# Last experts with their column halves in neighbouring column groups, step sizes with stationary weights, gate bias as two rows in one pass

### Which function is being tuned?

```python
def token_mixer(h, ...):
    proj = h @ w_in                      # 4608 columns, 48 step sizes (dt), 2048 gate columns
    u_f, z, xbc, dt_raw, gate_logits = jnp.split(proj, [i1, i2, i3, i4], axis=-1)
    ...
    dt_f = jax.nn.softplus(dt_raw[:, :, 0] + dt_bias[0])
    ...
    g = jax.nn.sigmoid(gate_logits.reshape(bn, length, N_BRANCH, D_MODEL) + b_gate)
    merged = g[:, :, 0] * f_branch + g[:, :, 1] * s_branch
    return merged @ w_out, h_f, h_b

def expert_choice_ffn(h, w_router, w_e_gate, w_e_up, w_e_down):
    cap = EC_FACTOR * length // N_EXPERTS            # 32 tokens for each of 16 experts
    aff = jax.nn.softmax((h @ w_router).astype(jnp.float32), axis=-1)
    top_aff, top_idx = lax.top_k(jnp.swapaxes(aff, 1, 2), cap)
    xe = jax.vmap(lambda hb, ib: hb[ib])(h, top_idx)
    hid = jax.nn.silu(jnp.einsum('becd,edf->becf', xe, w_e_gate)) * jnp.einsum('becd,edf->becf', xe, w_e_up)
    ye = jnp.einsum('becf,efd->becd', hid, w_e_down) * top_aff[..., None]
    return scatter_add(top_idx, ye)                  # back to the 256 tokens
```

### What was edited?

Five things, in order of the diff.

- The pieces of the last experts lie in the ring expert by expert, and `product` uses them one by one: for each block of rows, the two halves of 512 columns of the same expert go to neighbouring column groups (group k for the first half, group k+1 for the second) in two banks. So the second half of an expert's hidden rows stands 32 rows further, and the down product and the final sum take this into account: the shares matrix is also made with its groups of 32 shifted (`SWR`, `SWRT`; GpSimd shifts it).
- The transposes of the shares matrix and their copies are moved from the end of the choice into the gate product of the first group, after its second expert; the spread of the last norm's gain goes behind the first up product, and ScalarE copies it in place of VectorE.
- The step sizes: the weights (48 columns) are stationary and the 512 tokens move, even blocks into rows 0 to 47 and odd blocks into rows 64 to 111. VectorE copies both to SBUF (before it cuts the tokens), and 8 small products with the identity turn and sum them.
- The gates' bias is cut in a high and a low row by GpSimd (12 small operations ahead of time), and one fp32r pass with two rows of ones adds it, where before one row went in as float32.
- Semaphores and buffers that go with these.

```diff
@@ -321,10 +321,9 @@
         for m in "gud":
-            for e0 in (4 * g, 4 * g + 2):
+            for e in range(4 * g, 4 * g + 4):
                 for h in range(2):
-                    for e in (e0, e0 + 1):
-                        W.add((2, e, m, h), cols(last_experts[m][0, e], 0, k0=512 * h, k=4, width=D), "pe", k=4, width=D)
+                    W.add((2, e, m, h), cols(last_experts[m][0, e], 0, k0=512 * h, k=4, width=D), "pe", k=4, width=D)
     end2 = len(W.rows)
@@ -3023,6 +3022,8 @@
     dt_negated, dt_exped, dt_made = S.new("dt_negated", "dve"), S.new("dt_exped", "act"), S.new("dt_made", "dve")
+    dt_kept, dt_turned = S.new("dt_kept", "dve"), S.new("dt_turned", "pe")
+    dt_rows = XWs[1][:, 0:512]
     sums_made, sums_taken = S.new("sums_made", "pe"), S.new("sums_taken", "dve")
@@ -3061,6 +3062,13 @@
                 last.then_inc(used.sem if i == 3 else conv_made.sem, 1)
+                if i == 0:
+                    pe.wait_ge(*dt_kept(1))
+                    for c in allc:
+                        for row in (0, 64):
+                            last = mm(bank(7)[:, c * 48:c * 48 + 48], dt_rows[:, c * P:(c + 1) * P],
+                                      ident[:, row:row + 48], row == 0, row == 64)
+                    last.then_inc(dt_turned.sem, 1)
                 return
@@ -3096,9 +3104,9 @@
         pe.wait_ge(*landed(n))
-        for c in allc:
-            for k in range(8):
-                last = mm(bank(7)[:, c * 48:c * 48 + 48], HT[:, k, c * P:(c + 1) * P], w[:, k, 0:48], k == 0, k == 7)
+        for k in range(8):
+            row = 64 * (k % 2)
+            last = mm(bank(7)[row:row + 48, :], w[:, k, 0:48], HT[:, k, :], k < 2, k > 5, skip_group_check=True)
         last.then_inc(used.sem, 1)
@@ -3181,13 +3189,19 @@
+        dve.memset(dt_rows, 0.0).then_inc(dt_kept.sem, 1)
         dve.wait_ge(*cw_turned(0))
         dve.tensor_copy(cw, bank(6)[:, 0:80]).then_inc(cw_taken.sem, 1)
+        dve.wait_ge(*consumed(W.at["dt", 0]))
+        dve.wait_ge(*dt_kept(0))
+        for row in (0, 64):
+            last = dve.tensor_copy(dt_rows[row:row + 48, :], bank(7)[row:row + 48, :])
+        last.then_inc(dt_kept.sem, 1)
         for q in range(4):
...
         dve.wait_ge(*ssd_in(2))
-        dve.wait_ge(*consumed(W.at["dt", 0]))
+        dve.wait_ge(*dt_turned(0))
         vs.settle(dve.tensor_tensor(v4(DT), v4(bank(7)[:, 0:192]), dtb.unsqueeze(1).to_broadcast([P, 4, 48]), ALU.add))
@@ -3416,7 +3430,11 @@
     sn, junk = room("ssd_norm", 1536, 14336), room("junk", 1536, 15872, mybir.dt.bfloat16)
-    dft, bgt = room("dft", 1280, 16640), room("gate_bias", 2 * D, 17920, parts=1)
+    dft, bgt = room("dft", 1280, 16640), room("gate_bias", 2 * D, 17920, parts=2)
+    bias_high, bias_parts = tile("bias_high", 512, SQ0, F32R, parts=2), room("bias_parts", 2 * D, 17920, F32R, parts=2)
+    bias_taken = tile("bias_taken", 512, SQ0, parts=2)
+    one_rows, below = tile("one_rows", P, CP0, F32R, parts=2), column(16, 1)
+    bias_made = S.new("bias_made", "pool")
     SB = chunked(room("SB", 2 * D, 10240), 2)
@@ -3475,7 +3493,18 @@
         pool.dma_start(dft, I["consts"][:, C_DL:C_DL + 1280]).then_inc(dft_in.sem, 16)
-        pool.dma_start(bgt, to_row(I["b_gate_2"][0].rearrange("a b -> (a b)"))).then_inc(bgt_in.sem, 16)
+        pool.dma_start(bgt, to_row(I["b_gate_2"][0].rearrange("a b -> (a b)")).to_broadcast([2, 2 * D])).then_inc(bgt_in.sem, 16)
+        pool.tensor_copy(one_rows, ones[0:2, :]).then_inc(bias_made.sem, 1)
+        pool.tensor_scalar(below[0:2, :], ident[0:2, 1:2], -1.0, None, ALU.mult).then_inc(bias_made.sem, 1)
+        pool.wait_ge(*bgt_in(0))
+        for n in range(4):
+            sl = slice(512 * n, 512 * n + 512)
+            pool.wait_ge(*bias_made(3 * n + 1))
+            pool.tensor_copy(bias_high, bgt[:, sl]).then_inc(bias_made.sem, 1)
+            pool.wait_ge(*bias_made(3 * n + 2))
+            pool.tensor_scalar(bias_taken, bias_high.bitcast(F32), below[0:2, :], None, ALU.mult).then_inc(bias_made.sem, 1)
+            pool.wait_ge(*bias_made(3 * n + 3))
+            pool.tensor_tensor(bias_parts[:, sl], bgt[:, sl], bias_taken, ALU.add).then_inc(bias_made.sem, 1)
@@ -3499,7 +3528,7 @@
             for b in outs:
-                mm(b, ones[0:1, :], bgt[:, n * 512:n * 512 + 512], True, False)
+                mm(b, one_rows, bias_parts[:, n * 512:n * 512 + 512], True, False)
             for q in range(4):
@@ -3551,7 +3580,7 @@
                 last.then_inc(used.sem if c else four_made.sem, 1)
-        pe.wait_ge(*bgt_in(0))
+        pe.wait_ge(*bias_made(13))
         gate(0)
@@ -3774,6 +3804,8 @@
     SW = X[:, 2, :].rearrange("p (c e s) -> p c e s", c=2, e=16)
+    SWR = X[:, 3, :].rearrange("p (c e s) -> p c e s", c=2, e=16)
+    SWRT = chunked(room("SWRT", 1024, 16640), 4)
     m16 = room("m16", 528, 17664)
@@ -3798,6 +3831,10 @@
         pool.dma_start(chunked(rw, 8)[:, :, 0:16], I["w_router_2"][0].rearrange("(c p) e -> p c e", p=P)).then_inc(rw_in.sem, 16)
+        pool.wait_ge(*sw_made(1))
+        by_group = lambda a: a.rearrange("p c (g k) s -> p (c g) (k s)", k=4)
+        pool.tensor_copy(by_group(SWR)[:, :, 32:P], by_group(SW)[:, :, 0:96]).then_inc(sw_moved.sem, 1)
+        pool.tensor_copy(by_group(SWR)[:, :, 0:32], by_group(SW)[:, :, 96:P]).then_inc(sw_moved.sem, 1)
@@ -3847,12 +3884,6 @@
             rows_of(lambda c: HL[c], k, False, True).then_inc(xe_made.sem, 1)
-        pe.wait_ge(*sw_made(1))
-        for c in xc:
-            pe.wait_ge(*even_taken(2 * c))
-            for i in range(4):
-                last = pe.transpose(bank(c)[:, i * P:(i + 1) * P], SW[:, c, 4 * i:4 * i + 4, :].rearrange("p e s -> p (e s)"), ident)
-            last.then_inc(sw_turned.sem, 1)
@@ -3866,8 +3897,6 @@
             act.copy(XE[:, k, :], bank(k)).then_inc(odd_taken.sem, 1)
-        act.wait_ge(*sw_turned(1))
-        act.copy(SWT[:, :, P:2 * P], chunked(bank(1), 4)).then_inc(odd_taken.sem, 1)
@@ -3913,8 +3942,6 @@
             dve.tensor_copy(XE[:, k, :], bank(k)).then_inc(even_taken.sem, 1)
-        dve.wait_ge(*sw_turned(0))
-        dve.tensor_copy(SWT[:, :, 0:P], chunked(bank(0), 4)).then_inc(even_taken.sem, 1)
@@ -3927,69 +3954,83 @@
         meet(eng)
     S.retire(1, parts_made, parts_kept, rw_set, logits, af_turned, pz_turned, shifted, af_made, placed_, af_exped)
-    S.retire(2, picked, sw_made, sw_turned)
+    S.retire(2, picked, sw_made)
     S.retire(8, xe_made)
-    S.retire(4, row_turned, row_made, row_low)
-    S.retire(5, even_taken, odd_taken)
+    S.retire(4, row_turned, row_made, row_low, even_taken, odd_taken)
     silu_, hidden, h_turned, h_taken = S.new("silu", "act"), S.new("hidden", "dve"), S.new("h_turned", "pe"), S.new("h_taken", "dve")
     ye_taken, summed = S.new("ye_taken", "act"), S.new("tokens_summed", "pe")
-    gate_spread, gate_taken = S.new("gate_spread", "pe"), S.new("gate_taken", "dve")
+    gate_spread, gate_taken, sw_taken = S.new("gate_spread", "pe"), S.new("gate_taken", "act"), S.new("sw_taken", "act")
     f_squared, f_scaled, f_rooted = S.new("f_squared", "act"), S.new("f_scaled", "dve"), S.new("f_rooted", "act")
     finished, out_stored = S.new("finished", "dve"), S.new("out_stored", "act_q", 16)
     def experts_tensor():
-        def pair(b, T, g, j, mt):
-            for part in range(2):
-                both = [piece((2, 4 * g + k, mt, part)) for k in (j, j + 1)]
-                for _, n in both:
+        def product(b, T, g, mt):
+            for k in range(4):
+                if g == 0 and mt == "g" and k > 1:
+                    shares_tensor((SW, SWR)[k - 2], 2 * k - 4)
+                for part in range(2):
+                    w, n = piece((2, 4 * g + k, mt, part))
                     pe.wait_ge(*landed(n))
-                for i in range(4):
-                    c = 4 * part + i
-                    for h in range(2):
-                        for k, (w, _) in zip((j, j + 1), both):
-                            first = 32 * k if mt == "d" else 32 * (4 * g + k)
-                            last = mm(bank(b + h)[32 * k:32 * k + 32, :], T[:, c, first:first + 32],
+                    for i in range(4):
+                        c = 4 * part + i
+                        first = 32 * ((k + part) % 4) if mt == "d" else 32 * (4 * g + k)
+                        for h in range(2):
+                            row = 32 * ((k + h) % 4)
+                            last = mm(bank(b + h)[row:row + 32, :], T[:, c, first:first + 32],
                                       w[:, i, 512 * h:512 * h + 512], c == 0, c == 7)
-                            if i == 3 and h:
-                                last.then_inc(used.sem, 1)
-        for h in range(2):
-            last = mm(bank(h), ident[0:12, 10:11].to_broadcast([12, P]), MOD[:, h * 512:h * 512 + 512], True, True)
-        last.then_inc(gate_spread.sem, 1)
+                    last.then_inc(used.sem, 1)
+        def shares_tensor(src, b):
```

(36 more changed lines are left out.)

### What did one profiled run look like?

One profiled execution on the slowest core, in us unless ns is written; L12 is line 12 of the kernel. 1 busy time (PEld: TensorE's weight loads), 2 busy tenths in 40 slices (PEclk: granted clock), 3 DMA queues, 4 the chain that ended last, 5 costly groups with the idle time before them and its releaser, 6 DMA issues.

```text
span 2821.5 us, 31643 instructions
## 1 busy us (share of the span) xinstructions
PE 2405.8 (85%) x12971; PEld 1503.4 (53%) x12971; DVE 1265.4 (45%) x2017; ACT 978.7 (35%) x1552; POOL 93.4 (3%) x155
## 2 busy tenths in 40 slices
PE   5977787589999999598899999979889968777687
PEld 3745655478888887453443434348577652222222
DVE  2478446489999998446300000035665450000001
ACT  3345323277778887324100000034354330000000
POOL 1010300100000000200000000000000000000000
PEclk8989988799999999799899999989999989999998
DMA  9279910289999997656599999953013568999997
GB/s 343 90 276 331 366 63 26 92 312 392 394 393 392 392 385 284 232 194 248 218 409 409 409 409 409 409 216 120 30 51 106 193 229 318 409 409 409 409 409 280
DMA packets 242410, 809.04 MB, mean 287 GB/s; under 512 B 10211, under 2 KB 10377, under 8 KB 242000
## 3 DMA queue, kind: packets, MB, share of 16 engines
q1 hardware_dynamic: 226688, 753.88, 69.4%
q0 software_dynamic: 12000, 37.15, 3.7%
q10 hardware_dynamic: 3568, 15.88, 1.4%
HBM read 775.27 MB, written 31.60 MB: 286 GB/s over the span
## 4 chain that ended last, share of the span: by engine, by line
PE 64%; DMA 19%; DVE 9%; ACT 3%; issue 3%; SPq 1%; DVEq 0%; POOL 0%; PEldq 0%; ACTq 0%; PEld 0%; POOLq 0%
PE PS L256 61%; DMA ring<-in_w_e_down 7%; DMA ring<-in_moe_w_up 4%; DMA ring<-in_w_e_up 3%; DMA ring<-in_w_e_gate 2%; PE PS L2223 1%; DVE hgrn L1024 1%; DMA ring<-in_moe_w_gate 1%; DMA ring<-in_moe_w_down 1%; SPq L395 1%; DMA ring<-in_ada_w 1%; DVE hgrn L1014 1%; PE PS L571 0%; DVE SM L2859 0%; DVE cut L431 0%
## 5 line engine op out<-in xcount | busy, mean ns | idle before, releaser
L431 DVE TENSOR_TENSOR cut<-ring,cut 128x1024 fp32r<-128x1024 f32 x492 | 584.1, 1220 | 251.1 <-ACT cut L423 239.8
L423 ACT CAST cut<-ring 128x1024 fp32r<-128x1024 f32 x492 | 508.9, 1053 | 344.5 <-PE PS L256 316.7
L256 PE MATMUL PS<-cut,xeT 128*128 128x512 f32 x1536 | 364.7, 394 | 3.2 <-DVE cut L431 3.2
L256 PEld LDWEIGHTS PS<-cut,xeT 128*128 128x128 f32 x1536 | 285.8, 189 | 67.7 <-DVE cut L431 6.3
L256 PE MATMUL PS<-ring,XE 128*32 128x512 f32 x1008 | 228.6, 608 | 63.2 <-DMA ring<-in_w_e_up 41.5
L256 PE MATMUL PS<-ring,hidT 128*64 128x512 f32 (+1 forms) x1024 | 231.7, 605 | 50.4 <-DMA ring<-in_w_e_down 40.6
L256 PE MATMUL PS<-ring,xeT 128*64 128x512 f32 x1024 | 230.8, 600 | 15.4 <-DMA ring<-in_moe_w_gate 8.3
L256 PE MATMUL PS<-cut,parts 128*128 128x512 f32 x864 | 212.1, 408 | 28.0 <-DVE cut L431 18.3
L256 PE MATMUL PS<-parts,cut 128*128 128x512 f32 x864 | 204.7, 397 | 3.6 <-DVE cut L431 3.6
L256 PEld LDWEIGHTS PS<-cut,parts 128*128 128x128 f32 x864 | 169.2, 197 | 72.1 <-issue 18.9
L4018 DVE TENSOR_TENSOR X<-X,PS 128x512 f32<-128x512 f32 x8 | 5.1, 684 | 421.3 <-PE PS L256 421.3
(11 more groups left out here) (568 smaller groups left out, 2605.6 us busy)
## 6 DMA issues: line engine op xcount, KB each, us to landing
ring<-in_moe_w_gate SPq DMA_DIRECT2D x64, 2048.0 KB, 12.3
ring<-in_moe_w_up SPq DMA_DIRECT2D x64, 2048.0 KB, 12.4
ring<-in_moe_w_down SPq DMA_DIRECT2D x64, 2048.0 KB, 12.2
ring<-in_w_e_up SPq DMA_DIRECT2D x32, 2048.0 KB, 23.5
ring<-in_w_e_down SPq DMA_DIRECT2D x32, 2048.0 KB, 23.6
ring<-in_w_e_gate SPq DMA_DIRECT2D x31, 2048.0 KB, 23.5
ring<-in_ada_w SPq DMA_DIRECT2D x24, 2048.0 KB, 12.1
ring<-in_w_in SPq DMA_DIRECT2D x13, 2048.0 KB, 7.8
```

What stands on the lines that cost most here:

```text
L256: return pe.matmul(o, l, r, start=start, stop=stop, **kw)
L423: act.copy(self.bufs[i % len(self.bufs)][0], w).then_inc(self.high.sem, 1)
L431: dve.tensor_tensor(low, w, high.bitcast(F32), ALU.subtract).then_inc(self.low.sem, 1)
```

### How long did it take before?

| | us |
|---|---|
| median of 3 runs | 2827.58 (2825.16 to 2828.57) |
| profiled execution, its own time | 2823.28 |
| span of its profile | 2821.5 |
| TensorE busy in the span | 2405.8 (85%) |
| HBM over the span | 286 GB/s on average |
| HBM in 2360 to 2780 us of the span | 409 GB/s in every stretch of 60 us |
| HBM in 2330 to 2340 us | 3 GB/s |
| TensorE busy in 2180 to 2240 us (mixer's products) | 60.00 of 60.00 |
| TensorE busy in 2420 to 2480 us (last experts) | 45.29 of 60.00 |

### Faster or slower?

New time over old: 0.9893, so faster.

The changed kernel takes 2797.12 us (median of 4 runs, 2794.41 to 2797.71) against 2828.07 us before in the same comparison: ratio 0.9893, interval 0.9878 to 0.9909. That is 31 us less by the medians, outside the forecast range of 2805 to 2818. The two profiled executions are 25.8 us apart (2821.5 and 2795.7 us), at the low end of the interval (25.7 to 34.5 us).

A forecast was written before the change was run, and what follows sets the result against it. The prediction took TensorE to bound the mixer and the weight stream the last experts. Savings of 6 + 1.5 + 5.5 + 3.5 = 16.5 us gave 2811 us, range 2805 to 2818.

The forecast's parts named there:

- Gate bias: Mixer gates: 16 bias records of 7.9 us become half as many, 1.8 us; about 6 us less on TensorE's path.
- Step sizes: Mixer step sizes: 64 records of 10.9 us become 16 wide plus 16 small ones; 1.5 us less.
- about 9 us at the same low clock: Time claimed for the 16 wide paired and 16 small step-size records, with TensorE's clock as low as before.
- VectorE's later cuts: After the step sizes: VectorE's cuts come later but can hide behind the four float32 convolutions; no size given.
- Restart of the weight stream: Start of the last experts: the next weight load is issued 4.5 to 6.5 us earlier, say 5.5, a lead kept throughout.
- what was forecast (2.7 us): Before the last experts: without the transposes' copies and the gain's spread, the experts begin about 2.7 us earlier.
- The first piece: Start of the last experts: one piece alone needs half the matmuls, 5 us, or nearly 7 at a low clock.
- The end: After the last landing: 16 records of 3.5 us remain instead of 32 taking 7.08 us; 3.5 us less.
- the way to 2990 us: Last experts: one expert's halves might not overlap, a piece taking about 7 us against 5.1 us landing; given little chance.

### Why the forecast fell short

The main cause of the gain beyond the forecast is TensorE's granted clock. Two of the old forms, the float32 bias passes on one row and the 64 narrow step-size records, were each followed by a fall from 1.00 (2.4 GHz) to 0.50 (1.2 GHz) while the engine was busy without a gap. Replacing them saved their own time and gave the neighbouring, unchanged work its clock back. The step that failed is the price of a form: the forecast took it from the form's own records alone, put the clock that the neighbours get back at nothing, and took the new step sizes to run at the same low clock as the old.

**Gate bias: forecast 6 us (16 records of 7.9 us become 8 of 1.8 us), 9.8 us between the two traces.** The passes themselves save less than said: a block took 1.91 us from its start to the next product and takes 0.66 us, 5.0 us in four blocks. Two dips of the clock, behind the first and the third block, cost 1.54 us each in the 48 records of products behind them (13.01 us, where the same records took 11.47 us without a dip): 3.1 us. With the bias alone changed that stretch fell by 8.1 us and the kernel by 6.5 us (3.7 to 9.3). What shows that the one-row form brings the dips is a kernel that kept all 16 float32 records but ran them on 128 rows in place of one: no dip, the stretch 4.7 us shorter, of which the two dips are 3.1 us, and the kernel 3.3 us faster with an interval that just reaches no change. The remaining 1.7 us of the 9.8 sit in a dip nearly 60 us ahead of the first bias block, at the first Fourier products (8.80 us, then 7.10 us). All five traces with the old step sizes have it, also the one where these records moved 192 columns and kept their own clock at 1.00, and the two with the new step sizes have not; why was not tested.

The Trainium skill, page "TensorE: Matmul & The Clock Gate", section "Part 1", says that the engine's clock is gated by how busy it has been and has a level of 1.2 and one of 2.4 GHz; the traces agree on the two levels, and they show a fall with 2.00 of 2.00 us busy, so the busy time of the profile alone did not tell where it would come.

**Step sizes: forecast 1.5 us, 5.0 us between the two traces.** The forecast's step "about 9 us at the same low clock" failed (and from 10.9 us it gives 1.9 us, not 1.5). The 16 wide records took 3.6 us at 1.00 and the small turning products 1.9 us, so 5.5 us in place of 10.9 us, and the convolutions behind them went from 15.4 to 14.3 us. Nearly all of this is clock: in their first 2 us, still at 1.00, 21 of the narrow records passed, a rate at which 64 would take 6.1 us (an estimate). The norm's transposes ahead went the other way, 5.01 to 6.64 us, as before's trace had its clock up early. Three other traces with the narrow records took 53.0 us for this stretch, 8 us more than the changed kernel's 45.0 us, and with the step sizes alone changed the kernel took 7.6 us less. The same 64 records with four times the columns kept the clock at 1.00 and made the kernel 2.9 us faster, although they did more. VectorE's later cuts were no new wait, as forecast.

**Restart of the weight stream: forecast 5.5 us, 5.1 us, by other parts.** Moving the transposes, copies and the gain's spread out of the choice did what was forecast (2.7 us): from the choice's last product to the experts' first matmul it took 4.18 us and then 1.37 us, 2.8 us less. The first piece was mis-sized. It was to need 5 to 7 us and took 3.66 us, so 5.1 us were saved where 2 to 4 were forecast. Half of the 32 records' 7.1 us at full clock explains 3.5 us of that; the rest is a dip right behind the gain's spread, at the first experts' matmuls, which five traces of five with the old order have (8.8 us for the first pair) and the two with the new order have not. No run moved the spread alone, and at its new place no dip follows it, so what caused this dip stays open. That makes 7.9 us, and 2.8 us of it were lost again: in the changed kernel's trace the clock came up later in the choice than in before's (router products 1.93 and 1.07 us). With the experts alone changed the clock came up in time, the next load was issued 8.1 us earlier than before, and the kernel was 12.0 us faster. So it was luck that 5.1 us is near the forecast. Against the four other traces with the old experts, whose clock was low at the router as in the changed kernel's, the restart comes 6.5 to 6.8 us earlier. What sets the clock in the choice stays open.

**The end: forecast 3.5 us, 3.4 us.** 16 records of 3.65 us stand behind the last landing in place of 32 of 7.08 us. The two halves of one expert overlap in neighbouring column groups as two experts did before, and the stream kept its length (455.7 us in both), so the way to 2990 us did not come about.

The sum of the changed stretches is 23.3 us by the traces; 2.5 us more of their difference lie ahead of any changed code. The timed medians are 31 us apart, with an interval of 25.7 to 34.5 us. The profiled execution of before flatters that kernel: its clock was up early at the norm (3.0 us) and in the choice (1.4 to 1.7 us) compared with the other traces of the same code. These 4.4 to 4.7 us with the 25.8 us of the traces come to some 30 us, an estimate that agrees with the timed 31 us. The three parts timed alone saved 6.5, 7.6 and 12.0 us, 26.1 us together; their intervals are wide enough for the other 5 us.

### What carries over to other kernels?

Where a stretch of TensorE is busy without a gap, read the granted clock in stretches of a few microseconds before pricing a form. If it falls at small or thin matmuls, the price of these is their own time plus what the work behind them loses, and the cure may even be more work in the same place, as the fourfold columns showed. Before comparing two traces, look whether the clock came up at the same point in stretches that the change does not touch: between traces with the same code there, it moved the norm and what follows by 3 us. When a stream of weights is the bound, only its start and the work behind its last piece count; using pieces up one by one shortens both.

### What did the runs show of the hardware that was not expected?

- The granted clock fell from 1.00 to 0.50 with TensorE busy in 2.00 of 2.00 us, under 64 records of 48 columns (four traces of four), and did not under the same records with 192 columns.
- It fell behind blocks of float32 matmuls of one row in all four traces that have them, though not behind each block (two of four blocks in two traces, three of four in the other two), and not behind the same records on 128 rows (one trace), nor behind the fp32r pass on two rows (two traces).
- A block of four one-row records held the next product back until 1.91 us after its start, one of four 128-row records until 1.32 us; half of these 0.6 us came back in the products behind (11.47 and 11.76 us). The Trainium skill, page "TensorEngine Tiling (Array Packing)", section "Key Properties", says that changing the tiling mode drains TensorE; whether such a drain is part of the 1.91 us, no run here shows.
- GpSimd's 12 operations on two rows of 512 took 0.60 to 2.93 us each and were done 80 us before the first gate.
